# Causal mask of the first mixer: written into the score banks by ScalarE instead of added by bf16 products

## The edit

For heads 1 to 15 ScalarE copies, with a scale of 1e30, a table of zeros and ones into the three score banks of a head, once the exponentials of the head before have read them; the score products add onto it with no `start`. Head 0 keeps its bf16 products. The table lies in the tile of the later masks and is made by GpSimd at the beginning.

```diff
@@ -8,6 +8,7 @@
 BF16 = mybir.dt.bfloat16
 I32 = mybir.dt.int32
 U8 = mybir.dt.uint8
+I8 = mybir.dt.int8
 ALU = mybir.AluOpType
 ACT = mybir.ActivationFunctionType
 AX_X = mybir.AxisListType.X
@@ -40,6 +41,7 @@
 OFF = [P * t * (t + 1) // 2 for t in range(TB)]
 
 SCORES = ((3, 2, 0), (2, 3, 0), (1, 4, 0), (0, 4, 2 * P))
+SEEDS = ((2, 0, 4), (3, 1, 4), (4, 2, 5))
 
 PIECES = (tuple((t, 0, t * P) for t in range(4)),
           tuple((t, 1, (t - 1) * P) for t in range(1, 4)) + ((3, 3, 3 * P),),
@@ -244,6 +246,7 @@
             c2 = sb("c2", [48, S], F32R, mem)
             ident16 = sb("ident16", [P, P], BF16, mem)
             causal16 = sb("causal16", [P, 2, P], BF16, mem)
+            seed8 = masks[:, 0:TB + 1, :]
             qk_scale = sb("qk_scale", [P, 1], at=mem)
             bf_col = sb("bf_col", [FOX_H, 1], at=mem)
             least = sb("least", [P, TB], at=mem)
@@ -315,6 +318,7 @@
             sem("qk_done"), sem("qk_hi_made"), sem("qk_lo_made"), sem("qk_moved"))
         scores_done, least_made, exp_made, rinv_made = (
             sem("scores_done"), sem("least_made"), sem("exp_made"), sem("rinv_made"))
+        seeded, seed_made = sem("seeded"), sem("seed_made")
         probs_act, probs_dve = sem("probs_act"), sem("probs_dve")
         probs_turned, pT_hi_made, pT_lo_made = sem("probs_turned"), sem("pT_hi_made"), sem("pT_lo_made")
         o_done, o_hi_made, o_lo_made = sem("o_done"), sem("o_hi_made"), sem("o_lo_made")
@@ -577,6 +581,8 @@
 
             step(pool.memset(causal16[:], 0.0))
             select(causal16[:], ALU.is_ge, MASKED, 0, [[0, 2], [-1, P]]).then_inc(fox_consts_made, 1)
+            step(pool.memset(seed8, 0))
+            select(seed8[:, TB - 1:TB + 1, :].bitcast(I8), ALU.is_ge, 1.0, 0, [[0, 2], [-1, P]]).then_inc(seed_made, 1)
 
             step(pool.memset(qk_scale[:], 1.0))
             pool.memset(qk_scale[0:FOX_HD, :], -FOX_HD ** -0.5).then_inc(fox_consts_made, 1)
@@ -847,6 +853,15 @@
                     act.activation(probs[:, OFF[t]:OFF[t] + w], bank[b][:, first:first + w], ACT.Exp, scale=-1.0,
                                    bias=least[:, t:t + 1], accum_out=rsum[:, t:t + 1]).then_inc(exp_made, 1)
 
+            def seed(h):
+
+                act.wait_ge(exp_made, h * TB)
+                if h == 1:
+                    act.wait_ge(seed_made, 1)
+                for b, first, last in SEEDS:
+                    act.activation(bank[b][:, 0:(last - first) * P].rearrange("p (a n) -> p a n", n=P),
+                                   seed8[:, first:last, :], ACT.Copy, scale=MASKED).then_inc(seeded, 1)
+
             def normalise(h):
                 act.wait_ge(rinv_made, h + 1)
                 for t in (1, 0):
@@ -881,6 +896,7 @@
             keep_v(1)
             exps(0)
             normalise(0)
+            seed(1)
             keep_qk(1)
             split_hi(0, 0, 6)
             keep_qk(2)
@@ -890,6 +906,8 @@
                     exps(head + 1)
                     normalise(head + 1)
                 keep_o(head)
+                if head + 2 < FOX_H:
+                    seed(head + 2)
                 for c, half in HALVES_OF.get(head, ()):
                     split_hi_half(c, half)
                 if head + 3 < FOX_H:
@@ -1342,21 +1360,25 @@
             def scores(h):
 
                 pe.wait_ge(qk_moved, (h + 1) * MOVES * 16)
-                if h:
-                    pe.wait_ge(exp_made, h * TB)
                 par = h % 2
                 for m, (t, bk, first) in enumerate(SCORES):
                     w = (t + 1) * P
                     to, mine = bank[bk][:, first:first + w], slice(t * P, (t + 1) * P)
-                    pe.matmul(to, qa[:, par, mine], ka[:, par, 0:w], start=(m < 3), stop=False, skip_group_check=True)
-                    pe.matmul(to, qb[0:FOX_HD + 2, par, mine], kb[0:FOX_HD + 2, par, 0:w], start=False, stop=False,
+                    if h and m < len(SEEDS):
+                        pe.wait_ge(seeded, (h - 1) * len(SEEDS) + m + 1)
+                    pe.matmul(to, qa[:, par, mine], ka[:, par, 0:w], start=(h == 0 and m < 3), stop=False,
                               skip_group_check=True)
-                    if m == 1:
+                    done = pe.matmul(to, qb[0:FOX_HD + 2, par, mine], kb[0:FOX_HD + 2, par, 0:w], start=False,
+                                     stop=(h > 0), skip_group_check=True)
+                    if h == 0 and m == 1:
                         for u, b in ((3, 2), (2, 3)):
                             pe.matmul(bank[b][:, u * P:(u + 1) * P], ident16[:], causal16[:, 0, :], start=False,
                                       stop=True, skip_group_check=True).then_inc(scores_done, 1)
-                pe.matmul(bank[4][:, P:3 * P], ident16[:], causal16[:].rearrange("p a n -> p (a n)"), start=False,
-                          stop=True, skip_group_check=True).then_inc(scores_done, 1)
+                    elif h == 0 and m == 3:
+                        pe.matmul(bank[4][:, P:3 * P], ident16[:], causal16[:].rearrange("p a n -> p (a n)"), start=False,
+                                  stop=True, skip_group_check=True).then_inc(scores_done, 1)
+                    elif h and m != 2:
+                        done.then_inc(scores_done, 1)
 
             def turn_probs(h):
                 pe.wait_ge(probs_dve, h * 2 + 2)
```

## The program it belongs to

```python
def block(args):
    qb, cqb, tb = args
    logits = jnp.einsum('bhqd,bshd->bhqs', qb, k).astype(jnp.float32) * scale
    logits = logits + cqb[..., :, None] - c[:, :, None, :]
    mask = k_pos[None, :] <= tb[:, None]
    logits = jnp.where(mask, logits, -jnp.inf)
    p = jax.nn.softmax(logits, axis=-1)
    return jnp.einsum('bhqs,bshd->bqhd', p.astype(v.dtype), v)
```

## The kernel as it stood

| | us | share of the span |
|---|---|---|
| profiled execution, device time | 1167.48 | |
| its span | 1165.7 | |
| PE (TensorE matmul) | 1153.4 | 99% |
| PEld (weight loads) | 967.6 | 83% |
| DVE (VectorE) | 795.8 | 68% |
| ACT (ScalarE) | 559.9 | 48% |
| POOL (GpSimd) | 40.6 | 3% |

### One profiled run, no edit

One profiled execution on the slowest core, in us unless ns is written; L12 is line 12 of the kernel. 1 busy time (PEld: TensorE's weight loads), 2 busy tenths in 40 slices (PEclk: granted clock), 3 DMA queues, 4 the chain that ended last, 5 costly groups with the idle time before them and its releaser, 6 DMA issues.

```text
span 1165.7 us, 14808 instructions
## 1 busy us (share of the span) xinstructions
PE 1153.4 (99%) x5665; PEld 967.6 (83%) x5665; DVE 795.8 (68%) x1000; ACT 559.9 (48%) x785; POOL 40.6 (3%) x88
## 2 busy tenths in 40 slices
PE   8999999999999999999999999999999999999997
PEld 7788888888888888888878998898888888888886
DVE  5647777635875856948868685494469478387587
ACT  4446667527434535435565332253454354363444
POOL 2000000000000000000020101010000000000001
PEclk9999999999999999999999999999999999999999
DMA  9347655432062061251441330205022514305202
GB/s 289 74 88 152 140 133 154 135 110 78 32 198 91 28 225 36 72 180 37 128 131 45 101 98 12 73 1 181 11 99 73 180 37 137 116 36 180 82 34 83
DMA packets 116251, 119.08 MB, mean 102 GB/s; under 512 B 39010, under 2 KB 84098, under 8 KB 116196
## 3 DMA queue, kind: packets, MB, share of 16 engines
q1 hardware_dynamic: 113328, 117.26, 33.7%
q10 hardware_dynamic: 2868, 1.07, 0.4%
HBM read 103.57 MB, written 2.10 MB: 91 GB/s over the span
## 4 chain that ended last, share of the span: by engine, by line
PE 97%; DMA 1%; DVE 1%; ACT 0%; issue 0%; SPq 0%; POOL 0%; POOLq 0%; ACTq 0%; DVEq 0%
PE bank L1065 10%; PE bank L1068 10%; PE bank L1069 10%; PE bank L1230 9%; PE bank L1234 9%; PE bank L1235 9%; PE bank L1078 6%; PE bank L1082 6%; PE bank L1081 6%; PE bank L1334 2%; PE bank L1338 2%; PE bank L1337 2%; PE bank L1506 2%; PE bank L1382 2%; PE bank L1369 1%; PE bank L1455 1%
## 5 line engine op out<-in xcount | busy, mean ns | idle before, releaser
L650 ACT ACTIVATE w_hi<-w_stage 128x2048 fp32r<-128x2048 f32 x80 | 152.0, 1912 | 148.9 <-PE bank L1230 92.4
L1714 DVE TENSOR_TENSOR w_lo<-w_stage,w_hi 128x2048 fp32r<-128x2048 f32 x88 | 200.5, 2286 | 32.3 <-ACT w_hi L650 11.9
L1065 PE MATMUL bank<-hT_lo,w_hi 128*128 128x512 f32 x512 | 199.8, 390 | 0.0
L1069 PE MATMUL bank<-hT_hi,w_lo 128*128 128x512 f32 x512 | 199.3, 389 | 0.0
L1068 PE MATMUL bank<-hT_hi,w_hi 128*128 128x512 f32 x512 | 199.2, 389 | 0.0
L1230 PE MATMUL bank<-w_lo,u_hi 128*128 128x512 f32 x336 | 131.6, 392 | 0.0
L1235 PE MATMUL bank<-w_hi,u_lo 128*128 128x512 f32 x336 | 130.8, 389 | 0.0
L1234 PE MATMUL bank<-w_hi,u_hi 128*128 128x512 f32 x336 | 130.8, 389 | 0.0
L1065 PEld LDWEIGHTS bank<-hT_lo,w_hi 128*128 128x128 f32 x512 | 96.1, 188 | 20.7 <-DVE hT_lo L1788 0.5
L1069 PEld LDWEIGHTS bank<-hT_hi,w_lo 128*128 128x128 f32 x512 | 96.1, 188 | 20.0
L1068 PEld LDWEIGHTS bank<-hT_hi,w_hi 128*128 128x128 f32 x512 | 96.1, 188 | 19.5
(11 more groups left out here) (245 smaller groups left out, 2037.6 us busy)
## 6 DMA issues: line engine op xcount, KB each, us to landing
w_stage<-in_mlp_w_up_dram SPq DMA_DIRECT2D x32, 1024.0 KB, 5.5
w_stage<-in_mlp_w_down_dram SPq DMA_DIRECT2D x32, 1024.0 KB, 5.6
w_stage<-in_fox_w_in_dram SPq DMA_DIRECT2D x36, 256.0 KB, 5.0
w_stage<-in_gla_w_in_dram SPq DMA_DIRECT2D x8, 1024.0 KB, 5.4
qa<-qk_hi SPq DMA_DIRECT2D x32, 128.0 KB
w_stage<-in_fox_w_out_dram SPq DMA_DIRECT2D x4, 1024.0 KB, 5.3
w_stage<-in_gla_w_in_dram SPq DMA_DIRECT2D x8, 512.0 KB, 4.8
w_stage<-in_gla_w_out_dram SPq DMA_DIRECT2D x4, 1024.0 KB, 5.1
```

The costliest lines, as they stand in the source:

```text
L650: act.activation(w_hi[:, HI_SLOT[unit], :], w_stage[:, STAGE[unit], :], ACT.Copy).then_inc(w_hi_made, 1)
L1065: a = pe.matmul(out, w[0][:, k, :], x[1][:, k, :], start=(k == 0), stop=False)
L1069: a = pe.matmul(out, w[1][:, k, :], x[0][:, k, :], start=False, stop=(k == KT - 1))
L1714: dve.tensor_tensor(w_lo[:, to, :], w_stage[:, at, :], fp(w_hi[:, to, :]), ALU.subtract).then_inc(w_lo_made, 1)
```

## On the chip

Slower: a run takes 0.98% more time than it did.

The changed kernel takes 1178.93 us (median of 4 runs, 1178.85 to 1179.0) against 1167.65 us for the kernel before in the same comparison: 11.3 us slower, a ratio of 1.0098 with a 95% interval of 1.0086 to 1.0109. The forecast side was right and the size was not: 1173.5 us had been predicted, and the time lies outside the range of 1165.5 to 1178.

What follows compares the result with a forecast made beforehand. TensorE was taken to bound the first mixer, until a loop through ScalarE and VectorE makes it wait: twelve heads at 0.75 us are 9.0, less 0.9 slack and about 2 for the last heads, 6 us slower, 1173.5 us, range 1165.5 to 1178.

Steps and rivals of the forecast that it cites:

- The loop and its price a head: First mixer, ScalarE and VectorE: lateness adds up from head to head, period about 10.2 us, 0.75 us a head above the old.
- The cost of the copies: ScalarE, heads 1 to 15: three copies of 1280 columns a head between output copy and half split, counted at 1.3 us.
- What the products cost TensorE: First mixer, heads 1 to 15: three bf16 products dropped spare TensorE 0.2 us a head, 3.0 us in all.
- taking about 2 us off for the last heads: Last heads of the first mixer: no splits and shorter products, so about 2 us come off the loss.
- 9.0 - 0.9 - 2 = 6: First mixer: twelve heads at 0.75 us, less TensorE's one-time slack before its projection, less the last heads: 6 us slower.
- The strongest way to the other side: First mixer: copies fall into waits or VectorE catches up, TensorE never waits, 3.0 us off, 1164.5 us; over 0.2% faster: 0.17.

## Review

### Why the prediction had the side right and the size wrong

**The main cause.** The kernel became 11.3 us slower (1167.65 to 1178.93 us) because the three copies of a head, 1.41 us together, were put on ScalarE between the copy of a head's output and a half split (the making of the high part of half a unit of weights), which VectorE's half split, the making of the low part, waits for; VectorE's next work, the low part of q and k, frees the bank that TensorE projects into next. TensorE waited for that low part 11 times, 10.5 us in all, and once 1.9 us for the last of it, where before it waited 0.6 us there. With the same copies and only ScalarE's half splits moved into its wait before the exponentials, the kernel took 1167.68 us, and with only the copies moved behind the half splits 1170.93; so the loss hangs on the order of ScalarE's work and not on its amount. With the copies written and the products kept, so that nothing was added onto them, it took 1178.76 us: adding onto banks that ScalarE wrote is not what costs.

**The loop and its price a head: right.** The prediction held that the lateness goes round through ScalarE and VectorE from head to head and makes a period of about 10.2 us, 0.75 above TensorE's 9.44. Measured between heads 5 and 13: 10.23 us, 0.79 more. How the 0.9 us by which it saw the low part late in one head become 0.75 a head it did not work out, so that the size came out so near is in part luck. The runs give the step: with neither copies nor products (heads 1 to 15 left unmasked) the period was 9.24 us, so the copies lengthened the loop by 0.99 us, of which 0.2 went into the room that it had under TensorE's 9.44. The page "PSUM — Partial Sum Buffer" of the Trainium skill (section "Engine vs sequencer instructions") says that the queues of ScalarE and VectorE are strictly first in, first out; the trace of the changed kernel agrees: the high part of q and k had ended at 141.50 us, and the low part began at 141.96, as the half split ahead of it on VectorE (140.81 to 142.04) came to its end.

**The cost of the copies: right.** 1.3 us were counted, read from three copies of as many columns into another tile (1.35 us); the three seeds take 1.41. The page "ScalarE: Activation LUTs" of the Trainium skill (section "What ACT_TABLE_LOAD costs") gives 186 ns and 0.833 ns an element for an instruction with immediate scale and bias, and an overlap of about 93 ns between two in a row, an estimate of 3 x 0.186 + 1280 x 0.000833 - 2 x 0.093 = 1.44 us. The trace agrees: the three take 0.58, 0.48 and 0.48 us each and 1.41 together.

**What the products cost TensorE: too low, and it did not matter.** 0.2 us a head and 3.0 in all were taken; with the products gone and no copies in their place a head was 0.29 us shorter as long as nothing else held TensorE. Even then only 2.2 us reached the end (1165.23 us), because TensorE then met the loop, which had about 0.2 us of room a head. In the changed kernel the spared time became waiting.

**The step that failed: taking about 2 us off for the last heads, on the ground that they have no splits and shorter products.** Heads 11 and 12 have two half splits each, where the heads before them have one, and head 14 has two as well; only heads 13 and 15 have none. From one head's exponentials to the next ScalarE took 10.47 and 10.33 us there before (from 187.37 to 197.84 and 208.17), already 1.0 and 0.9 us over TensorE's period, and all but the one wait of 0.6 us was hidden in the slack that the earlier heads had left. After, that slack had been eaten, the same two stretches took 11.42 and 11.30 us (from 195.93 to 207.35 and 218.65), and all of the excess fell on TensorE, in waits of 2.0 and 1.9 us. The starts of ScalarE's exponentials before, the same after, and TensorE's two waits after:

```profile
197.84 0.69 ACT L847 ACTIVATE w_stage<-bank,least 128x512 f32<-128x512 f32 x1 [2.66 <-DVE least L1948]
208.17 0.69 ACT L847 ACTIVATE w_stage<-bank,least 128x512 f32<-128x512 f32 x1 [2.96 <-DVE least L1948]
```

```profile
207.35 0.69 ACT L853 ACTIVATE w_stage<-bank,least 128x512 f32<-128x512 f32 x1 [2.30 <-DVE least L1970]
218.65 0.69 ACT L853 ACTIVATE w_stage<-bank,least 128x512 f32<-128x512 f32 x1 [2.58 <-DVE least L1970]
```

```profile
205.34 0.47 PE L1352 MATMUL bank<-hT_lo,w_hi 128*128 128x512 f32 x1 [2.05 <-DVE qk_lo L1964]
216.59 0.47 PE L1096 MATMUL bank<-w_lo,vo 128*128 128x512 f32 x1 [1.91 <-issue]
```

The start of the scores, late against before, shows the sum:

| up to | lateness | what it adds |
|---|---|---|
| head 0 | +0.74 | before the loop begins |
| head 3 | +0.18 | -0.56: heads with slack, the products spared |
| head 13 | +7.81 | +7.63: ten heads at 0.76 |
| head 15 | +12.05 | +4.24: the two heads with two half splits, and a fall of TensorE's clock |
| end of the span | +11.5 | -0.55 behind them |

The prediction had 9.0 - 0.9 - 2 = 6. Ten heads of 0.76 instead of twelve of 0.75 and the slack come out much as it said (7.63 - 0.56 = 7.07 against 8.1); the heads behind them were entered as a gain of 2 and cost 4.24, and 0.74 at the start were not foreseen. With the -0.55 behind them that is the difference of 11.5 us between the two spans (1177.2 and 1165.7). Not all of the 4.24 is the half splits: after the second wait TensorE's granted clock fell, to 0.50 from 218 to 220 us. With copies and products both, in an execution whose clock stayed at 1.00 there, heads 13 to 15 took 21.31 us instead of 22.89, so some 1.6 us of the 4.24 came with the clock (an estimate from these two traces), and 1.0 us of difference was left at the end of the two spans (1176.2 and 1177.2).

**The strongest way to the other side** was that the copies fall into waits and 3.0 us come off. ScalarE had such waits, but another one than the one beside which the copies stood: with the half splits in the wait before the exponentials the period fell to 9.26 us. The kernel then stood level with before, not 3 us under it.

### What to carry to other kernels

Free time of an engine is no room for new work at any place in its order: follow what stands behind the new instruction, on the next engine too, and compare the whole loop with the period of the engine that bounds the kernel; here the loop had about 0.2 us of room a head and was given 1.41 us of copies, though ScalarE stood idle for 6.2 us of 20 before and for 5.1 after. Where work must be added, look for the wait in the same engine's order that the loop does not need, and move into it what others do not wait for soon. Slack that a few uneven heads live on counts as used: a steady lateness eats it first, and the uneven heads then pay in full.

### What was not expected of the hardware

GpSimd makes the table at the beginning, and with it its work reaches further into the time in which VectorE normalises the input. Four normalising instructions of VectorE took 1.82 us in the two kernels without the table and 2.52 to 2.54 us in the four with it. Before, then after (timelines of VectorE and of GpSimd):

```profile
12.72 1.82 DVE L1744 TENSOR_SCALAR hn<-h,rstd 128x512 f32<-128x512 f32 x4
```

```profile
13.04 2.54 DVE L1766 TENSOR_SCALAR hn<-h,rstd 128x512 f32<-128x512 f32 x4
```

```profile
12.14 0.63 POOL L584 MEMSET masks<- 128x640 uint8 x1
12.92 0.41 POOL L531 TENSOR_SCALAR_AFFINE_SELECT masks<-masks 128x256 int8<-128x256 int8 x1
13.27 0.37 POOL L587 MEMSET qk_scale<- 128x1 f32 x1
13.70 0.33 POOL L588 MEMSET qk_scale<- 64x1 f32 x1
14.09 1.21 POOL L589 MEMSET qb<- 2x1024 f32 x1
```

The table itself ends at 13.33 us; most of what runs beside the four instructions are the three memsets behind it. These slow down as well: 0.10, 0.09 and 0.95 us before, 0.37, 0.33 and 1.21 after. The first scores then start at 66.98 us where they start at 66.55 without the table, with inputs that arrived alike; 0.31 of the 0.74 us in the kernel after are its later input. That the two engines slow each other is read from this coincidence in the profiles; no run was made for it, and the cause is not shown.

After its long waits TensorE's clock fell. In the kernel after it was busy for 0.69 us of the 2 us from 214 and for 1.41 of the next 2; then the granted clock was 0.50 from 218 to 220 us, the level of 1.2 GHz, and 0.73 from 220 to 222:

```profile
214.00:216.00 2.00, 0.69 (x6) 1.00 0.01 3
216.00:218.00 2.00, 1.41 (x6) 0.92 0.87 203
218.00:220.00 2.00, 2.00 (x6) 0.50 0.71 165
220.00:222.00 2.00, 2.00 (x9) 0.73 0.11 25
```

An earlier wait, about as long, was not followed by a fall: busy for 1.29 and 0.67 us of the stretches from 202 and 204 us, the engine kept a clock of 1.00.

The kernel with the copies and the products both had one run at a mean clock of 0.999 with 1177.94 us and three at 0.997 to 0.998 with 1178.69 to 1178.85, and in the trace of the first the clock did not fall, with TensorE busy for 0.51 and 1.92 us of the stretches from 214 and 216 us. This suggests that the fall is worth some 0.8 us of the 11.3; no run was made for it.
